# The first expert's weights of a mixture-of-experts block: the second group asked for beside the first, the down groups after the output projection, and the modulation rows in another place

### What does this kernel compute?

```python
x = x + gate1 * rms_norm(hybrid_mixer(rms_norm(x) * (1 + scale1) + shift1))   # ends in o @ w_out
h = rms_norm(x) * (1 + scale2) + shift2
x = x + gate2 * rms_norm(moe_ffn(h))

# moe_ffn: 1024 tokens, 32 experts, 4 of them for each token, rows in blocks of 128
top_v, top_i = lax.top_k(xf @ w_router + b_router, 4)
def expert_block(xb, e):                        # xb: 128 gathered rows of h
    gu = xb @ w_gate_up[e] + b_gate_up[e]       # w_gate_up[e]: 1024 x 2048
    gate, up = jnp.split(gu, 2, axis=-1)
    gate = jnp.minimum(gate, 7.0); up = jnp.clip(up, -7.0, 7.0)
    act = (up + 1.0) * gate * jax.nn.sigmoid(1.702 * gate)
    return act @ w_down[e] + b_down[e]          # w_down[e]: 1024 x 1024
```

### What was edited?

GP1, S2, SH2 and XS move from slices 4 to 7 of W to the first 4096 columns of `late`, so slices 4 to 7 are free when the output projection starts. The second gate-up group of the first expert is issued right behind the first. The down groups are issued once the output projection's last matmul is done, ahead of the last tile's row stores. Nothing else differs.

```diff
--- before.py
+++ after.py
@@ -131,7 +131,7 @@
 
 
         MODR = R[:, 8192:12288].rearrange("p (j n) -> p j n", j=4)
-        GP1, S2, SH2 = (W[:, 5120 + j * D:5120 + (j + 1) * D] for j in range(3))
+        GP1, S2, SH2 = (late[:, j * D:(j + 1) * D] for j in range(3))
         GP2 = R[:, 11264:12288]
 
         XI = [W[:, 20480 + t * D:20480 + (t + 1) * D] for t in range(4)] + [R[:, 2048 + t * D:2048 + (t + 1) * D] for t in range(2)]
@@ -203,7 +203,7 @@
         bdn = R[0:NE, 10240:11264]
         PTv = [late[:, 1536 + 768 * b:2304 + 768 * b].rearrange("p (r n) -> p r n", r=2) for b in range(2)]
         SQ = sb("SQ", [P, D], mybir.dt.bfloat16)
-        XS = W[:, 4096:5120]
+        XS = late[:, 3072:4096]
         osq = R[:, 2048:2560].rearrange("p (h n) -> p h n", h=HEADS)
         PS = ctx.enter_context(nc.psum_tensor("PS", [P, 8, 512], F32))
 
@@ -438,11 +438,11 @@
 
             sp.wait_ge(at_or, 4 * NT)
             sp.wait_ge(mod_st, 16)
-            sp.dma_start(W[:, 5120:8192], mod_dram[:, 0:3 * D].broadcast_to([P, 3 * D])).then_inc(rows_in, 16)
+            sp.dma_start(late[:, 0:3 * D], mod_dram[:, 0:3 * D].broadcast_to([P, 3 * D])).then_inc(rows_in, 16)
             for b in range(2):
                 sp.dma_start(X1[:, 4 * b:4 * b + 4, :], x[0, b * 512:(b + 1) * 512, :].rearrange("(t p) d -> p t d", p=P)).then_inc(x_again[b], 16)
-            def store_rows():
-                for t in range(NT):
+            def store_rows(t0, t1):
+                for t in range(t0, t1):
                     sp.wait_ge(h2_row, t + 1)
                     sp.dma_start(h2_dram[t * P:(t + 1) * P, :], xn2[:, t % 2, :]).then_inc(h2_st[t % 2], 16)
                     sp.dma_start(x1_dram[t * P:(t + 1) * P, :], X1[:, t, :]).then_inc(x1_st, 16)
@@ -467,17 +467,18 @@
 
                     sp.wait_ge(og_Tr, NT)
                     gate_up(0)
-                    store_rows()
                     gate_up(1)
+                    store_rows(0, NT - 1)
                     sp.wait_ge(y_ps, NT)
+                    for g in range(2):
+                        down(g)
+                    store_rows(NT - 1, NT)
                     for h in range(2):
                         biases(h)
                     sp.wait_ge(x1_st, 16 * NT)
                     sp.wait_ge(xg_in, 16)
                     for g in range(2, 4):
                         gate_up(g)
-                    for g in range(2):
-                        down(g)
                     return
                 for g in range(4):
                     sp.wait_ge(lo_done, before * NS + nth(4 * g + 3))
```

### Where does the old version spend its time?

The page is one execution under the profiler, slowest core; times in us unless marked ns, Lnnn a source line. Parts: engine busy times, 40 slices in busy tenths (PEclk is TensorE's granted clock), DMA queues, the critical chain, the costliest instruction groups (busy, mean ns, idle before and its releaser), DMA issues.

```text
span 2592.9 us, 36766 instructions
## 1 busy us (share of the span) xinstructions
PE 2434.6 (94%) x11506; PEld 1883.5 (73%) x11506; DVE 2194.8 (85%) x2475; ACT 1858.2 (72%) x2286; POOL 306.9 (12%) x475
## 2 busy tenths in 40 slices
PE   3999888899699999999999999999999999999977
PEld 2467755655577888888888888888878888877762
DVE  6634568746798999999999999999999999988966
ACT  3124434711588889889888898898889988888861
POOL 3000033700200000000000000000000000000006
PEclk8999988999799999999999999999999999999998
DMA  7613310131799674707962967002993667999978
GB/s 300 258 65 146 130 66 1 37 135 65 276 397 394 253 275 176 301 32 275 395 249 71 344 259 299 32 32 84 370 395 114 236 242 287 396 394 397 397 279 304
DMA packets 231199, 593.72 MB, mean 229 GB/s; under 512 B 12960, under 2 KB 14284, under 8 KB 227948
## 3 DMA queue, kind: packets, MB, share of 16 engines
q1 hardware_dynamic: 211568, 521.80, 53.6%
q0 software_dynamic: 19584, 71.31, 7.3%
HBM read 536.43 MB, written 56.64 MB: 229 GB/s over the span
## 4 chain that ended last, share of the span: by engine, by line
PE 57%; DMA 10%; DVE 8%; issue 5%; SPq 2%; ACT 2%; POOL 2%; DVEq 0%; ACTq 0%; POOLq 0%
PE PS L1033 47%; DMA R<-in_b_gate_up_dram 9%; PE PS L997 4%; PE PS L715 3%; DVE Q L1812 3%; SPq L455 2%; POOL W L708 1%; DVE am L1669 1%; ACT Q L1360 1%; DVE W L1663 1%; PE PS L976 1%; PE PS L847 1%; DVE more_ring L1812 1%; ACT Q L1371 0%; SPq L463 0%
## 5 line engine op out<-in xcount | busy, mean ns | idle before, releaser
L1033 PE MATMUL PS<-Q 128*128 128x512 f32 x4992 | 1202.5, 393 | 3.3 <-DVE Q L1816 1.4
L1033 PEld LDWEIGHTS PS<-Q 128*128 128x128 f32 x4992 | 924.7, 188 | 195.9 <-issue 6.2
L1812 DVE TENSOR_TENSOR Q<-W,Q 128x1024 fp32r<-128x1024 f32 x832 | 977.6, 1217 | 45.0 <-ACT Q L1360 39.6
L1360 ACT ACTIVATE Q<-W 128x1024 fp32r<-128x1024 f32 x828 | 832.9, 1049 | 17.0 <-PE PS L1033 15.4
L1033 PE MATMUL PS<-more_ring,Q 128*128 128x512 f32 x2496 | 601.6, 390 | 11.3 <-DVE Q L1829 11.3
L1033 PEld LDWEIGHTS PS<-more_ring,Q 128*128 128x128 f32 x2496 | 467.3, 188 | 113.9 <-DVE more_ring L1812 16.8
L1812 DVE TENSOR_TENSOR more_ring<-W,more_ring 128x1024 fp32r<-128x1024 f32 x416 | 497.2, 1217 | 2.9 <-ACT more_ring L1360 2.3
L1360 ACT ACTIVATE more_ring<-W 128x1024 fp32r<-128x1024 f32 x416 | 432.6, 1056 | 61.8 <-PE PS L1033 59.3
L801 PE MATMUL PS<-Q 128*128 128x512 f32 (+1 forms) x768 | 162.6, 373 | 16.9 <-DVE Q L1537 9.3
L801 PEld LDWEIGHTS PS<-Q 128*128 128x128 f32 x768 | 135.1, 195 | 45.8 <-issue 15.0
L715 PE MATMUL PS<-ident,R 128*128 128x128 f32 x960 | 140.6, 283 | 24.3 <-DVE R L1841 10.5
(11 more groups left out here) (261 smaller groups left out, 1892.8 us busy)
## 6 DMA issues: line engine op xcount, KB each, us to landing
W<-in_w_gate_up_dram SPq DMA_DIRECT2D x256, 1024.0 KB, 14.0
W<-in_w_down_dram SPq DMA_DIRECT2D x64, 2048.0 KB, 14.5
R<-in_b_gate_up_dram SPq DMA_DIRECT2D x64, 512.0 KB, 13.2
expert_rows<-R POOLq DMA_DIRECT2D x52, 512.0 KB, 7.0
W<-in_w_ada_dram SPq DMA_DIRECT2D x24, 1024.0 KB, 7.2
expert_rows<-W SPq DMA_DIRECT2D x4, 4096.0 KB, 29.4
W<-in_w_in_dram SPq DMA_DIRECT2D x4, 2048.0 KB, 8.9
W<-in_x_dram SPq DMA_DIRECT2D x3, 2048.0 KB, 13.0
```

Source lines behind the costliest of these rows:

```text
L1033: m = pe.matmul(PS[:, 2 * h + a, :], rows[:, k, :], piece[place(s)][:, a * 512:(a + 1) * 512], start=(h == 2 and k == 0 and step == 0), st ...
L1360: a.activation(hi[place(s)], raw[:, s % NS, :], ACT.Copy).then_inc(hi_done, 1 + skip)
L1812: v.tensor_tensor(lo[place(s)], raw[:, s % NS, :], hi[place(s)].bitcast(F32), ALU.subtract).then_inc(lo_done, 1 + skip)
```

### How long did it take before?

| | |
|---|---|
| time, median of 3 runs (lowest to highest) | 2596.93 us (2593.51 to 2596.96) |
| profiled execution: time, span | 2594.5 us, 2592.9 us |
| TensorE (PE) busy | 2434.6 us, 94% |
| VectorE (DVE), ScalarE (ACT) busy | 2194.8 us, 85%; 1858.2 us, 72% |
| moved by DMA | 593.72 MB, mean 229 GB/s |
| chain that ended last, by share | PE 57%, DMA 10%, DVE 8%, issue 5% |
| largest DMA entry of that chain | bias rows of the experts (`in_b_gate_up_dram`), 9% |

### What happened to the run time?

Run time stayed within half a per cent, down by 0.32%.

The changed kernel took 2586.94 us (median of 6 runs, 2585.22 to 2590.49) against 2596.68 us for the kernel before (median of 6 runs). The ratio is 0.9968, with a 95% interval of 0.9958 to 0.9978, so 0.32% faster: 2596.68 x 0.0032 = 8.3 us, and by the interval 5.7 to 10.9 us. The two medians lie 9.7 us apart, within that interval. The profiled span went from 2592.9 to 2584.2 us.

What follows compares the result with a forecast made beforehand. Transfers at 395 GB/s bound the expert stage's start, TensorE everything after 838 us. Taking out 4.2 MB saves 10.6 us, less some 3 us of new DMA idleness: 2596.9 - 7.6 = 2589.3 us, range 2586 to 2593.5.

Steps and rivals of the forecast that it cites:

- The transfers set the pace at the start of the stage: Expert stage, 690 to 838 us: DMA engines busy throughout at 395 GB/s, TensorE idle 10.1 us.
- The second group and the moved rows: Second gate-up group (2.1 MB) lands during the output projection, where DMA engines are 14% busy, instead of after last row stores.
- The sum: Whole kernel: 4.2 MB less by 690 us saves 10.6 us, less some 3 us idleness: 2596.9 - 7.6 = 2589.3 us.
- The size: Gain for the whole kernel: 7.6 us, giving 2589.3 us.
- the term: Second expert's groups wait for the first expert's slots to come free: some 3 us of new DMA idleness.
- The ceiling: Start of expert stage: TensorE's 10.1 us idle bounds the gain, about 1 to 2 us of it start-up waits.
- The routing chain stays: 647 to 678 us: last row store held up a few us by down groups, but gather starts only at 673.76 us.
- The prediction's way to a slower kernel: At 515 to 545 us late rows slip first evictions some 3 us; down groups delay the gather: 2600 us; slower 0.04.

### Why was the prediction right, and which step failed?

**The main cause.** The kernel became 8.3 us faster (0.32%; 5.7 to 10.9 us by the interval) because both down groups of the first expert, 4.2 MB, were loaded from 647 us on, when the DMA engines were idle, instead of behind 680 us, where a stretch of four one-block experts is paced by the transfers at 395 GB/s. With the down groups put back alone the kernel took 2597.09 us, the time of before; with the down groups moved alone it took 2587.92 us, the whole gain. A block takes 34.5 us at TensorE's pace and 37.1 us at the transfers'. From TensorE's first product of the expert stage, the first five blocks took 194.85 us before and 186.33 us after, 8.5 us less. The next stretch, 838 to 950 us, has no idle time of TensorE in either kernel, and the lead was kept to the end: at the last store of a block it is 8.3 us, and the span is 8.7 us shorter.

**The transfers set the pace at the start of the stage: right.** ScalarE's waits between 690 and 838 us show the repeating gap. Columns: instructions, busy us and mean ns, then the idle time before them and what ended it. Before:

```profile
L1365 ACT ACTIVATE PS<-R 128x1024 f32<-128x1024 f32 x8 | 8.2, 1029 | 15.1 <-DMA R<-in_b_gate_up_dram 12.0 <-DVE Q L1829 3.2
```

After:

```profile
L1366 ACT ACTIVATE PS<-R 128x1024 f32<-128x1024 f32 x8 | 8.2, 1021 | 3.1 <-DMA R<-in_b_gate_up_dram 2.2 <-DVE Q L1830 0.8
```

Waiting for the bias behind the queued weights fell from 12.0 to 2.2 us. The bias is not the cause, only the last piece in the queue that an engine asks for; what made it late were the bytes ahead of it. The Trainium skill, in "HBM Reference", section "Specifications (TRN2)", puts a core that streams alone at about 425 GB/s, well above its share of about 358 when both cores of a pair stream. The 395 GB/s seen here, with one core at work, lie between the two.

**The second group and the moved rows: right that they are not where the gain is.** The sum gave all of it to the down groups. The second group had landed before the gather at 673.8 us in the kernel before too; with it back behind the last row stores, and the rows back in their old place, the five blocks took 186.57 us, against 186.33. Moving the rows merely frees the slots for it. The prediction had the second group land where the DMA engines are 14% busy (545 to 640 us); it landed before, between 516 and 544 us, where they had been 68% busy. That changed nothing in the sum.

**The size: 7.6 us forecast, 8.3 us measured by the runs, 8.5 us over the five blocks.** The forecast lies within the interval of the runs. The sum was 10.6 us of transfer (4.2 MB at 395 GB/s) less some 3 us of new DMA idle time. The trace after has the rate at 388 instead of 395 GB/s over 148 us, which is 148 x 7 / 395 = 2.6 us of idle time; 10.6 - 2.6 = 8.0 us. So the term was somewhat too large, and 0.5 us of the 8.5 us is left unexplained. Most of the idle time lies in one place, from 720 to 726 us, where the rate is 238 GB/s: 6 x (1 - 238 / 395) = 2.4 us. With one down group moved early instead of two, the five blocks gained 4.9 us for 5.3 us of transfer.

**The ceiling: wrong.** The prediction took TensorE's 10.1 us of idle time from 690 to 838 us, less 1 to 2 us of start-up, as the upper bound of the gain. That idle time does not measure what TensorE could gain. From the first product to the fifth store, before and after (columns: us, busy time and count of PE, PEld, DVE, ACT and POOL; granted clock, DMA share, GB/s):

```profile
683.84:878.69 194.85, 184.32 (x837) 149.16 (x838) 174.66 (x171) 162.21 (x178) 19.48 (x29) 1.00 0.94 356
```

```profile
683.83:870.16 186.33, 181.99 (x838) 149.88 (x838) 174.84 (x171) 162.24 (x178) 19.37 (x29) 1.00 0.93 349
```

Of the 8.5 us gained, 6.2 us were idle time (10.5 to 4.3 us) and 2.3 us stood in the busy time of the same matmuls (184.32 to 181.99 us). With the later four blocks at TensorE's pace and the first as it is now, 46.3 + 4 x 34.5 = 184.3 us, the gain would have been 10.6 us.

What limits the gain below that is not TensorE, but the slots. The prediction counted them as a loss of 3 us in its sum, but not as the bound. With another 4.2 MB of the first expert's weights left out (gate-up groups three and four), the five blocks took 187.17 us instead of 186.33, no gain at all, and the fourth block was still slow (37.11 us). The weights of the next expert can be asked for only when this expert's slots come free, and SyncE issued those loads at the same distance from the first product within 0.03 us with and without the extra 4.2 MB; the DMA engines paused in between (59 GB/s for 6 us). So transfers can be ahead of their need by at most the slots that are free. Worked out, and not tested by itself: such a lead is used up at the difference between the transfers' pace and TensorE's, 37.1 - 34.5 = 2.6 us in each one-block expert, and by the fourth block (36.61 us) it is gone. The Trainium skill, in "Perfetto Trace Analysis", section "Optimization Strategy", says that a gap that repeats on the engine that should be saturated can mean that there isn't enough SBUF for the next tile. The gap that repeats here, 2.6 us in each block, came with the DMA engines at 395 GB/s, so its cause is bytes; the pause of the DMA engines (59 GB/s) came with slots that were not free. A kernel with more slots was not tried.

Why the five blocks were 0.84 us longer with those 4.2 MB left out, and not equal, was not settled.

**The routing chain stays: right.** The last row store was issued at 657.07 us behind the down groups, and the gather started at 673.57 us (673.76 before). The prediction's way to a slower kernel, 2600 us, was that the early second group would delay the input and modulation rows that the output projection waits for. It did not open: TensorE was busy 29.31 us from 515 to 545 us in both kernels, with the DMA share up from 0.68 to 0.85.

### What carries over to other kernels?

Find the first stretch in which transfers set the pace, and move bytes out of it into a pause that comes before: each byte is worth nearly its time at the stretch's rate (here 2.1 MB gave 4.9 us of 5.3, and 4.2 MB gave 8.5 of 10.6) until the buffer's slots are released too late to take more. When that point is reached, further bytes saved are worth nothing (another 4.2 MB gave none). More slots or an earlier release might then help, which was not tried. The sign of that point is that the issuing engine's requests stand at the same times whatever was saved. Measure such a stage by the distance between a landmark that occurs once in each block: those of two kernels that differ in nothing that counts agreed within 0.25 us over five blocks (186.33 and 186.57 us, 194.85 and 194.70 us), where the runs of one kernel scattered by 5 to 12 us. And do not take an engine's idle time for the most that it can gain: its busy time can shrink too, here by 2.3 us.

### What was not expected of the hardware?

Issuing took longer here when more was queued. In the kernel before two gate-up transfers were issued at 516.71 us in 2.43 us; in the changed kernel four took this long:

```profile
516.50 11.51 SPq L455 DMA_DIRECT2D W<-in_w_gate_up_dram  x4
```

Nothing in the kernel holds SyncE up between these four. The shortest took 0.37 us and the longest 6.66 us. SyncE had nothing else to do until 540 us, so this cost nothing here.

The early part of the kernel, which none of these edits touches, does not take the same time in each execution: the request for the modulation rows stood at 510.38 us in the changed kernel's profile and at 513.88 and 517.63 us in two of the others. That is why the profiled spans of those two (2588.0 and 2594.6 us) say little about their edits, and their distances between blocks say much.
